# The up projection begins with the first half of the columns of four j in place of three

## What was changed

`NJ0` goes from 3 to 4, so half 0 of j = 3 is computed ahead of half 1 of j = 0, and half 1 and the samples of j = 3 follow those of j = 2. The accumulators are dealt out anew. The five lists of steps are written anew too, and differ in their early parts as well. On TensorE (PE) `B(0,0,'c')` and `B(0,0,'i')` now stand ahead of `A(1,..)`. On ScalarE `rt(1,0)`, the root of the first norm, stands behind `sq(1,1,1)`, the squares of the second half of chunk 1, and on VectorE `ss(1,0)`, the last step of the first norm's sum, behind `fold(1,1,0)`, with two `mkL` ahead of `m1(0,..)`. SyncE has one more `ldhs` ahead of `x2s(5,0)` and `ldxr(5,1)`.

```diff
-NJ0 = 3
+NJ0 = 4
-ACC = [0, 1, 0] + [(2 - n) % NACC for n in range(len(UNITS) - 3)]
+ACC = [0, 1, 0, 1] + [(2 - n) % NACC for n in range(len(UNITS) - 4)]
...
 # TensorE
-        cb(); N(1,0); A(0,0,'g'); A(0,0,'v'); A(0,1,'g'); A(0,1,'v'); N(1,1); A(0,2,'g'); A(0,2,'v'); A(0,3,'g'); A(0,3,'v'); A(1,0,'g'); A(1,0,'v')
-        A(1,1,'g'); A(1,1,'v'); A(1,2,'g'); A(1,2,'v'); A(1,3,'g'); A(1,3,'v'); B(0,0,'c'); B(0,0,'i'); B(0,0,'g'); B(0,1,'c'); B(0,1,'i')
+        cb(); N(1,0); A(0,0,'g'); A(0,0,'v'); A(0,1,'g'); A(0,1,'v'); A(0,2,'g'); N(1,1); A(0,2,'v'); A(0,3,'g'); A(0,3,'v'); B(0,0,'c'); B(0,0,'i')
+        A(1,0,'g'); A(1,0,'v'); A(1,1,'g'); A(1,1,'v'); A(1,2,'g'); A(1,2,'v'); A(1,3,'g'); A(1,3,'v'); B(0,0,'g'); B(0,1,'c'); B(0,1,'i')
...
-        O(5,4); O(5,5); O(5,6); O(5,7); U(1,0,0,0); U(1,0,0,1); U(1,0,1,0); U(1,0,1,1); U(2,0,0,0); N(2,5); U(2,0,0,1); U(2,0,1,0); U(2,0,1,1)
-        U(0,1,0,0); U(0,1,0,1); U(0,1,1,0); U(0,1,1,1); S(0); U(1,1,0,0); U(1,1,0,1); U(1,1,1,0); U(1,1,1,1); S(1); U(2,1,0,0); U(2,1,0,1)
-        U(2,1,1,0); U(2,1,1,1); S(2)
+        O(5,7); U(1,0,0,0); U(1,0,0,1); U(1,0,1,0); U(1,0,1,1); U(2,0,0,0); N(2,5); U(2,0,0,1); U(2,0,1,0); U(2,0,1,1); U(3,0,0,0); U(3,0,0,1)
+        U(3,0,1,0); U(3,0,1,1); U(0,1,0,0); U(0,1,0,1); U(0,1,1,0); U(0,1,1,1); S(0); U(1,1,0,0); U(1,1,0,1); U(1,1,1,0); U(1,1,1,1); S(1)
+        U(2,1,0,0); U(2,1,0,1); U(2,1,1,0); U(2,1,1,1); S(2); U(3,1,0,0); U(3,1,0,1); U(3,1,1,0); U(3,1,1,1); S(3)
...
 # ScalarE
-        cbc(); sq(1,0,0); sq(1,0,1); sq(1,1,0); rt(1,0); sq(1,1,1); tab_silu(); th(0,0); th(0,1); tab_root(); rt(1,1); tab_silu(); th(0,2); th(0,3)
+        cbc(); sq(1,0,0); sq(1,0,1); sq(1,1,0); sq(1,1,1); rt(1,0); tab_silu(); th(0,0); th(0,1); th(0,2); tab_root(); rt(1,1); tab_silu(); th(0,3)
...
 # VectorE
-        setup(0); setup(1); wc_half(); fold(1,0,0); fold(1,0,1); ss(1,0); fold(1,1,0); m1(0,0); m1(0,1); m1(0,2); m1(0,3); m1(0,4); m1(0,5); m1(0,6)
-        m1(0,7); fold(1,1,1); mkL(0); ss(1,1); uu(0,0); mkL(1); uu(0,1); mkL(2); m1(1,0); m1(1,1); m1(1,2); m1(1,3); uu(0,2); m1(1,4); m1(1,5)
+        setup(0); setup(1); wc_half(); fold(1,0,0); fold(1,0,1); fold(1,1,0); ss(1,0); mkL(0); mkL(1); m1(0,0); m1(0,1); m1(0,2); m1(0,3); m1(0,4)
+        m1(0,5); m1(0,6); m1(0,7); fold(1,1,1); mkL(2); ss(1,1); uu(0,0); uu(0,1); mkL(3); uu(0,2); m1(1,0); m1(1,1); m1(1,2); uu(0,3); m1(1,3)
...
 # SyncE
-        ldhs(0); ldhs(1); ldhs(2); ldhs(3); ldhs(4); x2s(5,0); ldxr(5,1); x2s(5,1); st_ncf(0)
+        ldhs(0); ldhs(1); ldhs(2); ldhs(3); ldhs(4); ldhs(5); x2s(5,0); ldxr(5,1); x2s(5,1); st_ncf(0); st_ncf(1)
```

More of the change, by code:

```diff
@@ L604, in N3 @@
             e.matmul(ps[:, b, 0:w], lhsT=On_r, rhs=sq7, start=False, stop=True).then_inc(s_N3, 1)
-        cb(); N(1,0); A(0,0,'g'); A(0,0,'v'); A(0,1,'g'); A(0,1,'v'); N(1,1); A(0,2,'g'); A(0,2,'v'); A(0,3,'g'); A(0,3,'v'); A(1,0,'g'); A(1,0,'v')
-        A(1,1,'g'); A(1,1,'v'); A(1,2,'g'); A(1,2,'v'); A(1,3,'g'); A(1,3,'v'); B(0,0,'c'); B(0,0,'i'); B(0,0,'g'); B(0,1,'c'); B(0,1,'i')
-        B(0,1,'g'); B(0,2,'c'); B(0,2,'i'); B(0,2,'g'); B(0,3,'c'); B(0,3,'i'); B(0,3,'g'); B(1,0,'c'); B(1,0,'i'); cv(0,0); cv(0,1); ce(0,0)
@@ L608, in _ @@
[L608 to L623, removed]
@@ new lines, in _ @@
+        B(0,1,'g'); B(0,2,'c'); B(0,2,'i'); B(0,2,'g'); B(0,3,'c'); B(0,3,'i'); B(0,3,'g'); B(1,0,'c'); cv(0,0); cv(0,1); ce(0,0); B(1,0,'i')
+        B(1,0,'g'); ce(0,1); va(0,0); B(1,1,'c'); va(0,1); B(1,1,'i'); B(1,1,'g'); cv(0,2); cv(0,3); B(1,2,'c'); B(1,2,'i'); N(1,2); ce(0,2)
+        ce(0,3); B(1,2,'g'); B(1,3,'c'); va(0,2); va(0,3); B(1,3,'i'); B(1,3,'g'); A(2,0,'g'); A(2,0,'v'); cv(1,0); cv(1,1); ce(1,0); A(2,1,'g')
+        ce(1,1); A(2,1,'v'); va(1,0); va(1,1); A(2,2,'g'); A(2,2,'v'); A(2,3,'g'); A(2,3,'v'); cv(1,2); cv(1,3); ce(1,2); O(0,0); ce(1,3); va(1,2)
@@ new lines, in _ @@
+        O(0,1); va(1,3); O(0,2); O(0,3); O(0,4); O(0,5); O(0,6); O(0,7); B(2,0,'c'); N(1,3); B(2,0,'i'); B(2,0,'g'); B(2,1,'c'); B(2,1,'i'); cv(2,0)
+        cv(2,1); A(3,0,'g'); A(3,0,'v'); ce(2,0); ce(2,1); A(3,1,'g'); A(3,1,'v'); N(2,0); va(2,0); A(3,2,'g'); A(3,2,'v'); va(2,1); A(3,3,'g')
+        A(3,3,'v'); B(2,1,'g'); cv(2,2); B(2,2,'c'); cv(2,3); B(2,2,'i'); B(2,2,'g'); ce(2,2); ce(2,3); B(2,3,'c'); B(2,3,'i'); B(2,3,'g'); va(2,2)
+        va(2,3); O(1,0); O(1,1); N(1,4); O(1,2); O(1,3); O(1,4); O(1,5); O(1,6); O(1,7); cv(3,0); cv(3,1); B(3,0,'c'); A(4,0,'g'); A(4,0,'v')
@@ new lines, in _ @@
+        ce(3,0); ce(3,1); A(4,1,'g'); A(4,1,'v'); N(2,1); va(3,0); A(4,2,'g'); A(4,2,'v'); va(3,1); A(4,3,'g'); A(4,3,'v'); cv(3,2); B(3,0,'i')
+        B(3,0,'g'); cv(3,3); B(3,1,'c'); B(3,1,'i'); B(3,1,'g'); B(3,2,'c'); B(3,2,'i'); B(3,2,'g'); ce(3,2); ce(3,3); B(3,3,'c'); B(3,3,'i')
+        B(3,3,'g'); va(3,2); va(3,3); O(2,0); O(2,1); N(1,5); O(2,2); O(2,3); O(2,4); O(2,5); O(2,6); O(2,7); cv(4,0); cv(4,1); B(4,0,'c')
+        A(5,0,'g'); A(5,0,'v'); ce(4,0); ce(4,1); A(5,1,'g'); A(5,1,'v'); N(2,2); va(4,0); A(5,2,'g'); A(5,2,'v'); va(4,1); A(5,3,'g'); A(5,3,'v')
@@ new lines, in _ @@
+        B(4,0,'i'); B(4,0,'g'); cv(4,2); cv(4,3); B(4,1,'c'); B(4,1,'i'); B(4,1,'g'); B(4,2,'c'); B(4,2,'i'); B(4,2,'g'); ce(4,2); ce(4,3)
+        B(4,3,'c'); B(4,3,'i'); B(4,3,'g'); va(4,2); va(4,3); O(3,0); O(3,1); O(3,2); O(3,3); O(3,4); O(3,5); O(3,6); O(3,7); cv(5,0); cv(5,1)
+        B(5,0,'c'); B(5,0,'i'); B(5,0,'g'); ce(5,0); ce(5,1); B(5,1,'c'); B(5,1,'i'); B(5,1,'g'); N(2,3); B(5,2,'c'); B(5,2,'i'); va(5,0); va(5,1)
+        B(5,2,'g'); B(5,3,'c'); cv(5,2); cv(5,3); B(5,3,'i'); B(5,3,'g'); ce(5,2); ce(5,3); O(4,0); va(5,2); va(5,3); O(4,1); O(4,2); O(4,3); O(4,4)
@@ new lines, in _ @@
+        O(4,5); O(4,6); O(4,7); U(0,0,0,0); U(0,0,0,1); O(5,0); O(5,1); O(5,2); N(2,4); O(5,3); U(0,0,1,0); U(0,0,1,1); O(5,4); O(5,5); O(5,6)
+        O(5,7); U(1,0,0,0); U(1,0,0,1); U(1,0,1,0); U(1,0,1,1); U(2,0,0,0); N(2,5); U(2,0,0,1); U(2,0,1,0); U(2,0,1,1); U(3,0,0,0); U(3,0,0,1)
+        U(3,0,1,0); U(3,0,1,1); U(0,1,0,0); U(0,1,0,1); U(0,1,1,0); U(0,1,1,1); S(0); U(1,1,0,0); U(1,1,0,1); U(1,1,1,0); U(1,1,1,1); S(1)
+        U(2,1,0,0); U(2,1,0,1); U(2,1,1,0); U(2,1,1,1); S(2); U(3,1,0,0); U(3,1,0,1); U(3,1,1,0); U(3,1,1,1); S(3)
@@ L827, in _ @@
         tab_root()
-        cbc(); sq(1,0,0); sq(1,0,1); sq(1,1,0); rt(1,0); sq(1,1,1); tab_silu(); th(0,0); th(0,1); tab_root(); rt(1,1); tab_silu(); th(0,2); th(0,3)
-        th(1,0); th(1,1); th(1,2); th(1,3); bc(0,0); bg(0,0); bc(0,1); bg(0,1); bc(0,2); bg(0,2); bc(0,3); bg(0,3); bc(1,0); yc(0,0); yc(0,1)
-        sq(1,2,0); ys(0,0); ys(0,1); bg(1,0); bc(1,1); tab_root(); lr(0,0); sq(1,2,1); lr(0,1); bg(1,1); tab_silu(); sl(0,0); sl(0,1); yc(0,2)
-        yc(0,3); bc(1,2); ys(0,2); tab_root(); rt(1,2); ys(0,3); lr(0,2); bg(1,2); bc(1,3); lr(0,3); bg(1,3); tab_silu(); th(2,0); sl(0,2); sl(0,3)
+        cbc(); sq(1,0,0); sq(1,0,1); sq(1,1,0); sq(1,1,1); rt(1,0); tab_silu(); th(0,0); th(0,1); th(0,2); tab_root(); rt(1,1); tab_silu(); th(0,3)
+        bc(0,0); th(1,0); th(1,1); th(1,2); th(1,3); bg(0,0); bc(0,1); bg(0,1); bc(0,2); bg(0,2); bc(0,3); bg(0,3); bc(1,0); yc(0,0); sq(1,2,0)
+        yc(0,1); ys(0,0); bg(1,0); ys(0,1); tab_root(); lr(0,0); sq(1,2,1); lr(0,1); bc(1,1); bg(1,1); tab_silu(); sl(0,0); sl(0,1); yc(0,2)
+        yc(0,3); bc(1,2); tab_root(); rt(1,2); ys(0,2); ys(0,3); bg(1,2); bc(1,3); lr(0,2); lr(0,3); bg(1,3); tab_silu(); sl(0,2); sl(0,3); th(2,0)
         yc(1,0); yc(1,1); ys(1,0); th(2,1); ys(1,1); tab_root(); lr(1,0); lr(1,1); tab_silu(); th(2,2); sl(1,0); sl(1,1); th(2,3); sq(1,3,0)
-        yc(1,2); yc(1,3); ys(1,2); ys(1,3); tab_root(); lr(1,2); sq(1,3,1); lr(1,3); tab_silu(); sl(1,2); sl(1,3); bc(2,0); sq(2,0,0); tab_root()
+        yc(1,2); yc(1,3); ys(1,2); ys(1,3); tab_root(); lr(1,2); sq(1,3,1); lr(1,3); tab_silu(); sl(1,2); sl(1,3); sq(2,0,0); bc(2,0); tab_root()
         rt(1,3); bg(2,0); sq(2,0,1); bc(2,1); yc(2,0); yc(2,1); tab_silu(); th(3,0); ys(2,0); ys(2,1); sq(1,4,0); th(3,1); tab_root(); rt(2,0)
@@ L844, in _ @@
         ys(5,2); ys(5,3); tab_root(); lr(5,2); lr(5,3); tab_silu(); sl(5,2); sq(2,4,0); sl(5,3); sq(2,4,1); uc(0,0,0); tab_root(); rt(2,4)
-        tab_silu(); ug(0,0); sq(2,5,0); uc(0,0,1); sq(2,5,1); uc(1,0,0); uc(1,0,1); ug(1,0); tab_root(); rt(2,5); uc(2,0,0); uc(2,0,1); uc(0,1,0)
-        tab_silu(); ug(2,0); uc(0,1,1); sr(0,0); sr(0,1); sr(0,2); s0(0,0); s0(0,1); ug(0,1); uc(1,1,0); sf(0); uc(1,1,1); sr(1,0); sr(1,1); sr(1,2)
-        ug(1,1); s0(1,0); s0(1,1); uc(2,1,0); sf(1); uc(2,1,1); sr(2,0); sr(2,1); sr(2,2); ug(2,1); s0(2,0); s0(2,1)
+        tab_silu(); ug(0,0); sq(2,5,0); uc(0,0,1); sq(2,5,1); uc(1,0,0); uc(1,0,1); ug(1,0); tab_root(); rt(2,5); uc(2,0,0); uc(2,0,1); uc(3,0,0)
+        tab_silu(); ug(2,0); uc(3,0,1); ug(3,0); uc(0,1,0); uc(0,1,1); sr(0,0); sr(0,1); sr(0,2); ug(0,1); s0(0,0); s0(0,1); uc(1,1,0); sf(0)
+        uc(1,1,1); sr(1,0); sr(1,1); sr(1,2); ug(1,1); s0(1,0); s0(1,1); uc(2,1,0); sf(1); uc(2,1,1); sr(2,0); sr(2,1); sr(2,2); ug(2,1); s0(2,0)
```

(39 more changed lines are left out.)

## The program it belongs to

```python
def _layer(x, buf_a, buf_b, buf_f, ...):
    h = _rmsnorm(x, norm_mix_g)
    proj = jnp.einsum('ntd,dc->ntc', h, w_in)
    a_val, a_gate, b_gate, c_gate, b_in = jnp.split(proj, ...)
    u = a_val * jax.nn.sigmoid(a_gate)
    ua, nbuf_a = _causal_dwconv(u, buf_a, w_conv_a)          # width 31
    ya = jax.nn.silu(_head_layernorm(ua + b_conv_a, gn_a_g, gn_a_b)) * beta_a
    z = c_gate * b_in
    zb, nbuf_b = _causal_dwconv(z, buf_b, w_conv_b)          # width 3
    yb = b_gate * zb * beta_b
    x = x + jnp.einsum('ntc,cd->ntd', jnp.concatenate([ya, yb], axis=-1), w_out)
    h = _rmsnorm(x, norm_ffn_g)
    up = jnp.einsum('ntd,df->ntf', h, w_up)
    upc, nbuf_f = _causal_dwconv(up, buf_f, w_conv_f)        # width 3
    gate, val = jnp.split(upc, 2, axis=-1)
    x = x + jnp.einsum('ntf,fd->ntd', jax.nn.silu(gate) * val, w_down)
    return x, nbuf_a, nbuf_b, nbuf_f
```

## Baseline

| what | value |
|---|---|
| median of 3 runs | 784.9 us (784.86 to 785.17) |
| the profiled execution | 785.18 us |
| its span on the slowest core | 782.8 us |
| spans of the eight cores | 778.5 to 782.8 us |
| TensorE (PE) matmuls, busy | 748.1 us, 96% |
| VectorE (DVE) busy | 551.5 us, 70% |
| ScalarE (ACT) busy | 379.3 us, 48% |
| GpSimd (POOL) busy | 259.3 us, 33% |
| chain that ended last: share of PE | 84% |
| mean granted TensorE clock | 0.996 to 0.999 |

### Its profile

How to read it: one execution, slowest core, us unless ns; L and a number is a source line. 1 busy time by engine, 2 the same in 40 slices (tenths; PEclk the granted TensorE clock), 3 DMA queues, 4 the chain that set the end, 5 groups by cost and what they waited for, 6 DMA issues and landing times.

```text
span 782.6 us, 14797 instructions; the slowest of 8 cores (778.5 to 782.8 us)
## 1 busy us (share of the span) xinstructions
PE 748.1 (96%) x4948; PEld 402.8 (51%) x4948; DVE 551.5 (70%) x717; ACT 379.3 (48%) x565; POOL 259.3 (33%) x315
## 2 busy tenths in 40 slices
PE   0999999999999999999999999999999999999996
PEld 0576665656556643544544544544544444444556
DVE  3847376777784778999899899899899505434345
ACT  2428777755854654555555555555555303111113
POOL 5015354342434442543443443443443300000000
PEclk9999999999999999999999999999999999999998
DMA  8999564644795950432242232232132580314023
GB/s 195 165 208 202 190 179 127 196 126 126 146 204 133 201 185 28 64 56 35 30 62 32 31 61 32 32 56 36 30 53 34 107 272 1 138 64 148 28 81 135
DMA packets 47880, 82.78 MB, mean 106 GB/s; under 512 B 9520, under 2 KB 32560, under 8 KB 47664
## 3 DMA queue, kind: packets, MB, share of 16 engines
q1 hardware_dynamic: 40368, 55.61, 24.9%
q0 software_dynamic: 6624, 25.69, 21.1%
q10 hardware_dynamic: 816, 0.56, 0.2%
HBM read 79.92 MB, written 19.71 MB: 127 GB/s over the span
## 4 chain that ended last, share of the span: by engine, by line
PE 84%; DMA 5%; DVE 3%; SPq 3%; issue 3%; ACT 1%; DVEq 0%; ACTq 0%
PE ps L550 38%; PE ps L588 20%; PE ps L444 12%; PE ps L526 8%; SPq L1356 3%; PE ps L565 3%; DMA arena<-xt 3%; DMA arena<-arena 3%; PE ps L487 2%; DVE arena L919 1%; DVE arena L930 1%; PE ps L509 0%; PE ps L502 0%; PE ps L492 0%; DVE arena L943 0%
## 5 line engine op out<-in xcount | busy, mean ns | idle before, releaser
L550 PE MATMUL ps<-arena 128*128 128x512 bf16 x1408 | 308.4, 378 | 2.9 <-DVE arena L930 1.2
L1042 DVE SCALAR_TENSOR_TENSOR arena<-ps,arena 128x1020 f32<-128x1020 f32 x176 | 222.4, 1277 | 31.1 <-ACT arena L755 21.9
L550 PEld LDWEIGHTS ps<-arena 128*128 128x128 bf16 x1408 | 135.0, 97 | 166.1 <-issue 4.4
L444 PE MATMUL ps<-arena 128*128 128x384 bf16 (+1 forms) x960 | 160.2, 322 | 7.8 <-DVE arena L919 5.8
L588 PE MATMUL ps<-arena 128*128 128x512 bf16 (+2 forms) x880 | 162.6, 347 | 0.0
L1275 POOL TENSOR_TENSOR arena<-arena 128x1020 bf16<-128x1020 f32 x44 | 103.7, 2357 | 123.1 <-DVE arena L1042 113.2
L755 ACT ACTIVATE arena<-ps,arena 128x1020 f32<-128x1020 f32 x88 | 97.7, 1110 | 92.6 <-PE ps L550 89.9
L444 PEld LDWEIGHTS ps<-arena 128*128 128x128 bf16 x960 | 91.5, 99 | 68.6 <-issue 16.9
L588 PEld LDWEIGHTS ps<-arena 128*128 128x128 bf16 x880 | 83.1, 98 | 78.5 <-issue 0.7
L1059 DVE TENSOR_TENSOR arena<-ps,arena 128x512 f32<-128x512 f32 (+2 forms) x40 | 24.4, 610 | 92.6 <-PE ps L588 92.6
L799 ACT ACTIVATE arena<-arena 128x512 f32<-128x512 f32 (+2 forms) x39 | 22.3, 572 | 127.3 <-DVE arena L1059 127.3
(11 more groups left out here) (97 smaller groups left out, 566.8 us busy)
## 6 DMA issues: line engine op xcount, KB each, us to landing
arena<-xt SPq DMA_DIRECT2D x20, 768.0 KB, 8.6
arena<-wup POOLq DMA_DIRECT2D x22, 512.0 KB, 6.2
x2d<-arena SPq DMA_DIRECT2D x10, 768.0 KB, 3.9
arena<-arena SPq DMA_DIRECT2D x64, 97.8 KB, 3.0
arena<-x2d SPq DMA_DIRECT2D x3, 2048.0 KB, 21.1
yt<-arena SPq DMA_DIRECT2D x6, 1024.0 KB, 4.2
arena<-wdn POOLq DMA_DIRECT2D x11, 512.0 KB, 6.4
arena<-winb POOLq DMA_DIRECT2D x4, 768.0 KB, 25.5
```

The costliest lines, as they stand in the source:

```text
L444: ins = e.matmul(ps[:, b, 0:n], lhsT=wt[:, k, off:off + 128], rhs=hT[i % 2][:, k, 0:n], start=(k == 0), stop=(k == 7))
L550: ins = e.matmul(ps[:, b, :], lhsT=wv[:, k, 128 * gv:128 * gv + 128], rhs=h2T[:, k, c0:c0 + 512], start=(k == 0), stop=(k == 7))
L1042: e.scalar_tensor_tensor(out=ac, in0=ps[:, b:b + 2, k:k + OW], scalar=wf(j, gv, k), in1=ac, op0=ALU.mult, op1=ALU.add).then_inc(s_ut, 1)
```

## A guess before measuring

TensorE, busy 96% of the span, was taken to bound the kernel, so a late start is carried to the end. The terms 4.9 - 0.7 - 1.2 = 3.0 us took 784.9 to 787.9 us, range 785.2 to 789.8.

## On the chip

The edit hardly moved the run time (+0.23%).

The changed kernel takes 786.75 us (median of 18 runs) against 784.88 us before; the ratio is 1.0023, with a 95% interval of 1.0015 to 1.003: 1.8 us slower. The profiled execution has a span of 785.0 us on its slowest core, core 2, and 779.7 us on its fastest. In the two profiled executions the spans of the eight cores differ by 4.3 us before and 5.3 us after, more than the change moves them.

The account below looks back on a forecast made before the run.

Parts of the forecast that it names:

- The start of the up projection gains 1.2 us, and no new wait appears: Up projection's start: half 0 of j = 3 fills the 1.19 us wait for the last chunk's normed rows; 1.2 us gained.
- The root behind the squares that wait for x delays projection A by 4.9 us: First norm on ScalarE: root ends near 24.5 us, projection A starts near 25.1 in place of 20.22, plus 4.9 us.
- 0.7 us comes back from the wait for chunk 1's h, and the rest is carried to the end: TensorE between 33.03 and 35.48 us: two groups of B fill about 1.5 us idle, about 0.8 remains, 0.7 comes back.
- B's weights: Ahead of chunk 1's A: weights land from 34.0 us on, before TensorE asks for them near 37.7.
- One place that the prediction named for the delay to vanish in: Last chunk's output projection, 2.0 us wait for x: late start may vanish there, giving 782.2 us; chance of faster 0.08.

Follow-up runs that it names:

- early part: Steps of all engines ahead of the up projection as in the changed kernel, the rest as in the kernel before: 788.29 us, 1.0021 of the kernel before.
- late part: Kernel before with only the fourth j in the first column half, and what follows it, changed: 784.56 us, 0.9972 of the kernel before.

## Afterwards

### Why the prediction was right, and which of its terms was off

The prediction was 787.9 us, slower, and the kernel took 786.75. Direction and mechanism held: the main cause of the loss is the first norm's root, which now stands on ScalarE behind squares that wait for x, and so starts projection A some 4 us late. What was mis-sized is how much of such a delay reaches the end: 2.75 us in the core mean (the mean span of the eight cores), where the prediction's terms 4.9 - 0.7 leave 4.2.

**The start of the up projection gains 1.2 us, and no new wait appears: held.** Half 0 of the fourth j fills the wait for the last chunk's normed rows. With only the up projection's part changed, the core mean fell by 1.45 us (± 0.4), and the time was 0.9972 of the kernel before. In the changed kernel the wait of 1.2 us is gone on all eight cores, and no new one stands at this place.

**The root behind the squares that wait for x delays projection A by 4.9 us: the mechanism held, the size was 3.9 in the profiled executions.** This is the main cause of the loss. The root of the first norm, which needs nothing of chunk 1, was put behind squares that waited 4.28 us for chunk 1's x (core 2); the root ran at 23.23 us in place of 17.93, and TensorE's first projection started on average 3.9 us later. With only the steps ahead of the up projection changed, the kernel was 2.75 us slower in the core mean. With the root and three steps of VectorE put back in the changed kernel, 2.4 us of the loss were gone; with the root alone put back, 1.7 us (core means, each against the kernel before on the same chip). The size was taken from core 0, where the squares started last before (22.50 us, against 19.83 and 19.54 on cores 1 and 3, and 20.86 on average). From the start of the squares to projection A the prediction had 2.6 us, and it was 2.7. But x lands at another time on each core and in each execution: in the changed kernel's profile the squares started at 20.2 us on average, on core 0 at 20.86, and core 0's own delay was 3.3 us. Between other pairs of kernels on one chip, one with the changed order of these steps and one with the old, the delay was 4.3 and 4.9 us. So 4.9 was too much for these two executions, and not out of reach.

"ACT/DVE are strict FIFO", states the Trainium skill in "TensorE: Matmul & The Clock Gate", section "Architectural detail: the array is 16× 32×32, not 1× 128×128". The trace agrees: in the changed kernel the root, whose input came from TensorE's matmul of 19.88 to 20.44 us, began at 23.23, only when the squares ahead of it were done.

**0.7 us comes back from the wait for chunk 1's h, and the rest is carried to the end: the wait held, the rest didn't.** The wait shrank from 1.5 to 0.9 us on average, so 0.6 came back. B's weights landed 1.3 to 3.3 us before TensorE asked for them; the prediction had 3.7. But the lag of 3.9 us was down to 2.7 us when chunk 1's A was done, and to 2.1 at chunk 1's output projection, and the changed early part alone cost 2.75 us in the core mean. What the prediction left out is that an early start wasn't worth its full length before. With the first A at 23.6 us, putting the root back brought the start to 21.8 and the core mean down by 1.7 us; putting three steps of VectorE back too brought it to 19.1, 2.7 us earlier, and the core mean down by only 0.6 more. The traces show two things that an early start runs into. The granted clock fell: on core 2 of the kernel before it was 0.75 between 36 and 42 us, on core 1 0.72 between 30 and 36, and 1.00 in the changed kernel. And on three cores TensorE had waited 0.2 to 0.9 us for the transfer that spreads u for the wide convolution, in the changed kernel on none. How the time that came back divides among these was read from traces only, and isn't separated by a run. One place that the prediction named for the delay to vanish in, a wait of TensorE for x before the last norm (2.0 us on core 0), took up nothing: over the eight cores it was 0.9 us on average before and 1.0 after.

**Was the B move the cause? No.** With the root and the three steps of VectorE put back and B left where the change put it, the kernel was 1.04 us faster in the core mean than the one before. With B put back too, it was 0.39 us faster. The intervals touch (± 0.3, ± 0.4), so nothing is claimed of B's order but that it isn't what made the change slow. About 1 us of the early part's cost shows even then, against the kernel whose early steps are all as before (1.45 us faster), and lies in steps that no run put back; which, stays open.

**The sum.** Measured in the core mean: +2.75 for the early part and -1.45 for the late part give +1.3, and the changed kernel measured +1.32. With the terms of the profiled executions the forecast's sum 4.9 - 0.7 - 1.2 = 3.0 becomes 3.9 - 1.3 - 1.3 = 1.3 us, which is the cores' mean; the time, which goes by the slowest core, rose by 1.8 us. That this lies nearer the forecast than the mean does is owed to the slowest core, which no term was about.

### What to carry to other kernels

When a change comes with a rewritten order, look in each engine's list for a step that now stands behind another with a later input: here one root behind one step of squares cost 1.7 us of the core mean, and the intended gain brought 1.45. Take the size of such a delay from all cores, not from one, when what ends last is a transfer, and expect it to differ between executions. And don't count an earlier start in full: the next transfers (weights, the spread of u) land at their own time, and TensorE runs into them.

### What was not expected of the hardware

- A short starved stretch can cost TensorE twice. In the kernel with only the up projection's part changed, core 3 waited 3.73 us for the transfer that spreads u; the granted clock in 80 to 86 us was 0.54, and 64 matmuls took 5.29 us in place of 2.81. Granted levels are 1.2 and 2.4 GHz, so about 0.9 of that stretch passed at the lower one. Thin waits did it too: in the kernel with the first norm's steps and two groups of B put back, with pauses of 0.21 to 0.74 us between single matmuls on core 3, the next stretch of 6 us stood at 0.76 and held 30 matmuls; the first stretch back at 1.00 held 43. "TensorE: Matmul & The Clock Gate" of the Trainium skill, section "What's actually happening", calls 1.2 GHz the idle state and 2.4 GHz the busy one; the trace agrees.
- It went with the early start. In the four profiled kernels whose first A comes near 19 us, a stretch between 30 and 48 us stood below 0.95 on 11 of 32 cores. In the four where it comes at 21.8 us or later, all of them stood at 1.00, though TensorE paused there too, four times for 0.2 us.
- It isn't the same on all cores. With only the up projection's part changed, the wait for the spread of u was 3.73 us on core 3, 2.3 on core 1, 1.6 on core 7 and none on the others, and core 3's span was 785.3 us against 778.6 on the fastest. Of these three only core 3 showed a lower clock.
